# Eight lasting half-slots for landed weights: where a streaming-encoder kernel keeps its weight blocks

## The chip, the cores and the metric

One Trainium2 chip, all 8 cores, one program on each. A core computes one chunk of 64 tokens of the output and everything before it that this chunk depends on. The time is device microseconds of the slowest core.

## The reference

A trunk of two layers over x (1 x 512 x 1024, float32). Layer 0: half a SwiGLU FFN, a gated linear recurrence (RG-LRU), half a SwiGLU FFN. Then one key/value projection. Layer 1: half an FFN, attention of each 64-token chunk over its own and the previous chunk (16 heads, 2 key/value heads, sinks), half an FFN, final norm.

```python
h = h + 0.5 * swiglu(rmsnorm(h, ffn_norm[l, 0]), ffn_w_gu[l, 0], ffn_w_down[l, 0])
# layer 0
h = h + rg_lru_block(rmsnorm(h, mix_norm[0]), w_in, conv_w, conv_b, gate_w, gate_b, a_param, w_out)
# layer 1
h = h + swa_sink_attention(rmsnorm(h, mix_norm[1]), k_band, v_band, valid, w_q, sinks, w_o, pos)
h = h + 0.5 * swiglu(rmsnorm(h, ffn_norm[l, 1]), ffn_w_gu[l, 1], ffn_w_down[l, 1])
```

The FFN widths are 1024 to 2 x 2816 and 2816 to 1024, so the weights are most of what a core must read: 312 blocks of 128 x 1024 floats (512 KiB each), some 164 MB.

## The kernel before

**Stages.** The weights are laid out on the host as one stream of 312 blocks in the order of use. TensorE works through them in that order and raises the semaphore w_used by one for each:

- blocks 0 to 67: the first FFN on all 512 tokens (the recurrence needs them). Weights and activations are split into a rounded part (hi) and the rest (lo), and three matmuls take hi x hi, hi x lo and lo x hi (lines 1351 to 1353). A ring of four slots holds the split weights, w_hi and w_lo.
- blocks 68 to 87: the mixer. The eight XB blocks (68, 69, 74, 75, 77, 78, 80, 81) use the split ring too; YB blocks are the gate branch, GATE blocks the recurrence's gates.
- blocks 88 to 95: the output projection of the mixer, on the last 128 tokens (the "band").
- blocks 96 to 139: gate and up weights of the second FFN on the band, the band FFN. They are split again: ScalarE rounds a block into a head (round_band_weights, line 716), VectorE subtracts it and writes the rest over the landed block (rest_of_band_weights, line 1113). Four heads are in use in turn (band_head, line 453). Then blocks 140 to 161, its down projection.
- blocks 162 to 311: FFN on the chunk's 64 tokens, key/value blocks 206 and 207, down projection, Q (230 to 237), attention, O (238 to 245), and the last FFN (246 to 311). Each block is used as it landed.

**Places.** Memory for landed blocks is a set of places. RAW_PLACES (line 117) gives each a window: from which block on and until which block it may be used. raw_places gives each block in turn the place that has been free longest. Where a place had a block before, the load waits until that block is used or split (load on SyncE, line 472 on); where it is new, it waits for what stood there (LAST_IN_SLOT for the ring's slots: the last split block in each is 80, 81, 66, 67). SyncE issues all loads in block order, so a load that waits holds up all behind it. The places: early (9) and more (3) from the start; first (9) up to the mixer; act (8) and prefix (4) after the first FFN; hg (8) after block 81; slot0 to slot3; and last (1), from block 92 on.

In a slot lie two blocks of room, w_hi and w_lo. Before, w_hi of the four slots also holds the four band heads, so raw blocks lie in w_lo to the end and in w_hi of slots 2 and 3 until OUT (88) at most. raw_ring is the same memory under another name, as are raw_hg and raw_act.

**The projection's steps.** In projection 0 (blocks 88 to 95) ScalarE and VectorE run projection_step after each block and projection_end behind the last: copy of the sums to po, turning on TensorE (proj_turned), the addition to h_band (add_half), the band's own split (round_band_x, rest_of_band_x), and the sums of squares. The first four band heads are made in the same steps.

Of the kernel before, what the change touches and what calls it, by code (L numbers as in the profile page):

```python
# [20 lines left out]
P = 128  # L21
# [82 lines left out]
for t in range(2, DT):  # L104
# [6 lines left out]
BAND_SPLITS = [FFN[0] + n for n in range(GU_BLOCKS)]  # L111
HEAD_SLOTS = (0, 1, 2, 3)
VIEWS = (27568, 28864)
assert sorted(LAST_IN_SLOT[n] for n in HEAD_SLOTS)[-1] < OUT
# [77 lines left out]
def trunk_program(nc, x, params, weights, tables, out):  # L192
    with ExitStack() as ctx:
# [38 lines left out]
        with ExitStack() as part:  # L232
            w_hi = sb("w_hi", [P, RING, BLK], F32R, where=part)
            w_lo = sb("w_lo", [P, RING, BLK], F32R, where=part)
            hg_hi = sb("hg_hi", [P, DT * S], F32R, where=part)
            hg_lo = sb("hg_lo", [P, DT * S], F32R, where=part)
            act_hi = sb("act_hi", [P, DT * S], F32R, where=part)
            act_lo = sb("act_lo", [P, DT * S], F32R, where=part)
            lru_x = sb("lru_x", [P, 4, S], where=part)
            band_g = sb("band_g", [P, DT, BAND], where=part)  # L240
            th = sb("th", [P, 2, S], where=part)
            lru_r = sb("lru_r", [P, 4, S], where=part)
            lru_i = sb("lru_i", [P, 4, S], where=part)
            xpad = sb("xpad", [P, 2, CONV - 1 + S + 1], where=part)
            sb("after_xpad", [P, 184], where=part)
            raw_more = sb("raw_more", [P, 3, BLK], where=part)


        taken[0] = overlaid
        with ExitStack() as part:  # L250
            raw_ring = sb("raw_ring", [P, 2 * RING, BLK], where=part)
            raw_hg = sb("raw_hg", [P, 8, BLK], where=part)
            raw_act = sb("raw_act", [P, 8, BLK], where=part)
            raw_first = sb("raw_first", [P, 9, BLK], where=part)

        taken[0] = overlaid
        with ExitStack() as part:
            sb("before_products", [P, 24 * BLK], where=part)
# [3 lines left out]
            gu = sb("gu", [P, 2, 2, S], where=part)  # L262
            sqs = sb("sqs", [P, 2, BAND], where=part)
            sqd = sb("sqd", [P, 2, 2, CHUNK], where=part)
            last_rstd = sb("last_rstd", [P, 2, CHUNK], where=part)
            kv_tok = sb("kv_tok", [P, 2, KV_HEADS, HEAD], where=part)
            k_dup = sb("k_dup", [P, KV_HEADS, 2, HEAD], where=part)
            v_dup = sb("v_dup", [P, KV_HEADS, 2, HEAD], where=part)
            stat = sb("stat", [P, 2, 7, 4], where=part)
            score_scale = sb("score_scale", [P, 2], where=part)  # L270
            raw_last = sb("raw_last", [P, BLK], where=part)

        def rounded(at, size):

            n = int(at >= VIEWS[0])
            return rounded_views[n][:, at - n * VIEWS[0]:at - n * VIEWS[0] + size]
# [3 lines left out]
        q_tok = gu[:, 0, :, :].rearrange("p a s -> p (a s)")  # L280
        prob = gu[:, 1, :, :].rearrange("p a (u t) -> p a u t", t=BAND)
        prob_turned = silu_t[:, :, :].rearrange("p a (u t) -> p a u t", t=BAND)
# [3 lines left out]
        def raw(b):  # L286

            name, n = PLACE[b]
            if name == "early":
                return raw_early[:, n, :]  # L290
            if name == "prefix":
                return h[:, 2 * n:2 * n + 2, :].rearrange("p a s -> p (a s)")
            if name == "last":
                return raw_last[:, :]
            if name.startswith("slot"):

                slot = int(name[-1])
                return raw_ring[:, slot + (1 - n) * RING, :]
            return {"hg": raw_hg, "act": raw_act, "first": raw_first, "more": raw_more}[name][:, n, :]
# [141 lines left out]
        def band_rest(b):  # L441

            name, n = PLACE[b]
            if name == "prefix":
                at = address["h"] + n * BLK
            elif name.startswith("slot"):
                slot = int(name[-1])
                at = address["raw_ring"] + (slot + (1 - n) * RING) * BLK
# [24 lines left out]
        def _(sp):  # L473
            def load(b):
# [63 lines left out]
        def _(act):  # L538
# [68 lines left out]
            def first_tap(t):  # L607

                if t in (0, 2):
                    wait_left(act, t // 2)  # L610
                if t >= 4:
# [8 lines left out]
            def gate(hb, n):  # L620

                g, t = n // 2, 2 * hb + n % 2
                if hb < 2 and n % 2 == 0:
                    wait_left(act, 4 + 2 * g + hb)
                if t >= 4 and g == 0:
# [12 lines left out]
            def decay(t):  # L638

                if t == 0:  # L640
                    wait_left(act, 3)
                if t >= 2:
# [115 lines left out]
            def ffn(f):  # L758
# [30 lines left out]
                for b in range(FFN[f], PROJ[p][0]):  # L789
                    if b + 3 in BAND_SPLITS[len(HEAD_SLOTS):]:  # L790
                        round_band_weights(b + 3)
# [83 lines left out]
        def _(dve):  # L875
# [278 lines left out]
            def projection_step(p, i):  # L1154
# [60 lines left out]
            def ffn(f):  # L1215
# [3 lines left out]
                def drain_chunk(b):  # L1219
# [6 lines left out]
                    if f == 0:  # L1226
                        dve.wait_ge(g_drained, n + 1)
                        nc.vector.scalar_tensor_tensor(gu[:, c % 2, 0, 0:cols], bank[2 * (c % 2) + 1][:, 0:cols],
                                                       column, silu_t[:, c % 2, 0:cols], ALU.mult,
                                                       ALU.mult).then_inc(u_drained, 1)  # L1230
                    else:
                        nc.vector.tensor_scalar(gu[:, c % 2, 0, 0:cols], bank[c % BANKS][:, 0:cols], column,
                                                None, ALU.mult).then_inc(g_drained, 1)
# [14 lines left out]
                for b in range(FFN[f], PROJ[p][0]):  # L1248
                    if b + 3 in BAND_SPLITS[len(HEAD_SLOTS):]:
                        rest_of_band_weights(b + 3)  # L1250
# [88 lines left out]
        def _(pe):  # L1339
# [206 lines left out]
            def ffn(f):  # L1546
# [7 lines left out]
                def turn_products(c):  # L1554
# [10 lines left out]
                    for k in range(cols // P):  # L1565
                        mm = turn(bank[6 + c % 2][:, k * BAND:(k + 1) * BAND], gu[:, c % 2, 0, k * P:(k + 1) * P], BAND)
                    mm.then_inc(gu_turned, 1)
# [201 lines left out]
```

## Time and profile before

| | us |
|---|---|
| two runs | 786.98 and 887.03, median 837.0 |
| profiled execution, its own time | 785.45 |
| its span, slowest of 8 cores | 783.2 |
| TensorE matmul busy | 742.9 (95%) |
| VectorE, ScalarE, GpSimd busy | 314.3, 259.6, 165.5 |
| read from HBM by a core | 164.96 MB, 211 GB/s over the span |

The profile is of one execution. Its own time is what was clocked for it, its span what lies between a core's first and last instruction. "Issue" of a DMA is when SyncE's queue gives it out; "landing" is when its 16 parts have raised the semaphore. A stretch's DMA share is the mean busy share of the core's 16 DMA engines. "Idle before <- releaser" is the time in which an engine did nothing before an instruction and what ended it.

### The profile page before, as it was taken

To read this page: it belongs to the slowest core of one execution; us is meant where nothing else is said; L and a number is where in the kernel's file an instruction comes from. 1 tells how busy PE (TensorE), PEld (TensorE's weight loads), DVE (VectorE), ACT (ScalarE), POOL (GpSimd) and SP (SyncE) were. 2 spreads that over 40 slices of the span, in tenths; PEclk is the share of its full clock that TensorE was granted. 3 is DMA by queue.
4 is the path that set the end of the run, shared out by engine and by line. 5 is a ranking of instruction groups with operands and counts; after the bars stand their busy time and mean duration, and the time that the engine had idled before them with its cause. 6 is when DMAs were issued, how large, how long until landed. Compare 5 with 4: busy or idle time off the path is not lost.

```text
span 783.2 us, 8038 instructions; the slowest of 8 cores (779.8 to 783.2 us)
## 1 busy us (share of the span) xinstructions
PE 742.9 (95%) x3170; PEld 501.0 (64%) x3170; DVE 314.3 (40%) x434; ACT 259.6 (33%) x347; POOL 165.5 (21%) x80
## 2 busy tenths in 40 slices
PE   3899999999999999999999999999999999999774
PEld 2688788888888888878866644888443344632211
DVE  3753214433311333433667869987012113221101
ACT  4632223333221332334237685886000001310001
POOL 0074453554443544443100000000000000000000
PEclk9999999999999999999999999999999999999999
DMA  8993333323223220111792499999999999999994
GB/s 237 334 325 101 116 113 108 108 80 108 95 95 108 81 81 27 54 55 54 239 320 85 153 319 290 309 340 326 336 339 326 342 324 337 323 338 328 339 329 144
DMA packets 47604, 165.74 MB, mean 212 GB/s; under 512 B 6224, under 2 KB 6352, under 8 KB 47568
## 3 DMA queue, kind: packets, MB, share of 16 engines
q1 hardware_dynamic: 46320, 163.99, 63.3%
q10 hardware_dynamic: 1248, 1.25, 0.6%
q8 instruction: 25, 0.41, 0.2%
q14 instruction: 11, 0.09, 0.0%
HBM read 164.96 MB, written 0.26 MB: 211 GB/s over the span
## 4 chain that ended last, share of the span: by engine, by line
PE 84%; DMA 9%; DVE 3%; ACT 2%; issue 1%; SPq 1%; DVEq 0%; ACTq 0%
PE bank L1351 16%; PE bank L1353 16%; PE bank L1352 16%; PE bank L1398 8%; PE bank L1423 7%; PE bank L1437 5%; PE bank L1410 5%; DMA raw_early<-weights_dram 4%; PE bank L1467 3%; DMA raw_act<-weights_dram 2%; DMA raw_hg<-weights_dram 2%; PE bank L1441 2%; PE bank L1515 1%; PE bank L1516 1%; PE bank L1482 1%
## 5 line engine op out<-in xcount | busy, mean ns | idle before, releaser
L1351 PE MATMUL bank<-hg_hi,w_hi 128*128 128x512 f32 x416 | 164.7, 396 | 13.4 <-DVE w_lo L439 13.4
L1352 PE MATMUL bank<-hg_lo,w_hi 128*128 128x512 f32 x416 | 162.6, 391 | 0.0
L1353 PE MATMUL bank<-hg_hi,w_lo 128*128 128x512 f32 x416 | 162.5, 391 | 0.0
L1351 PEld LDWEIGHTS bank<-hg_hi,w_hi 128*128 128x128 f32 x416 | 78.6, 189 | 31.3 <-issue 12.9
L439 POOL TENSOR_TENSOR w_lo<-raw_early,w_hi 128x1024 fp32r<-128x1024 f32 x30 | 74.9, 2502 | 110.0 <-ACT w_hi L546 110.0
L1352 PEld LDWEIGHTS bank<-hg_lo,w_hi 128*128 128x128 f32 x416 | 78.5, 189 | 17.1 <-issue 1.0
L1353 PEld LDWEIGHTS bank<-hg_hi,w_lo 128*128 128x128 f32 x416 | 78.5, 189 | 16.5
L439 POOL TENSOR_TENSOR w_lo<-raw_first,w_hi 128x1024 fp32r<-128x1024 f32 (+1 forms) x27 | 62.7, 2324 | 77.7 <-ACT w_hi L546 77.7
L900 DVE TENSOR_TENSOR tmp<-bank,norms 128x512 f32<-128x512 f32 x44 | 30.2, 691 | 118.3 <-PE bank L1353 118.2
L1351 PE MATMUL bank<-act_hi,w_hi 128*128 128x512 f32 x176 | 68.7, 390 | 1.3 <-DVE act_lo L961 1.3
L1353 PE MATMUL bank<-act_hi,w_lo 128*128 128x512 f32 x176 | 68.5, 389 | 0.0
L1352 PE MATMUL bank<-act_lo,w_hi 128*128 128x512 f32 x176 | 68.5, 389 | 0.0
L519 POOL TENSOR_TENSOR rs<-mean_sq,minus_half 128x1 f32<-128x1 f32 x6 | 4.2, 701 | 264.6 <-DVE mean_sq L1182 252.4
L546 ACT ACTIVATE w_hi<-raw_early 128x1024 fp32r<-128x1024 f32 x37 | 38.7, 1053 | 60.0 <-PE bank L1353 55.1
L546 ACT ACTIVATE w_hi<-raw_first 128x1024 fp32r<-128x1024 f32 (+1 forms) x29 | 28.9, 998 | 68.9 <-PE bank L1353 68.9
L971 DVE SCALAR_TENSOR_TENSOR h<-bank,h 128x512 f32<-128x512 f32 x24 | 16.6, 692 | 85.4 <-PE bank L1353 85.4
L961 DVE TENSOR_TENSOR act_lo<-tmp,act_hi 128x512 fp32r<-128x512 f32 x22 | 42.7, 1941 | 17.4 <-ACT act_hi L593 17.4
L589 ACT ACTIVATE tmp<-tmp 128x512 f32<-128x512 f32 x22 | 14.0, 634 | 86.0 <-DVE tmp L900 86.0
L1351 PEld LDWEIGHTS bank<-act_hi,w_hi 128*128 128x128 f32 x176 | 33.0, 188 | 8.9 <-DVE act_lo L961 2.1
L1353 PEld LDWEIGHTS bank<-act_hi,w_lo 128*128 128x128 f32 x176 | 33.0, 188 | 7.0
L1352 PEld LDWEIGHTS bank<-act_lo,w_hi 128*128 128x128 f32 x176 | 33.0, 188 | 6.8
L1437 PE MATMUL bank<-w_hi,rounded_view 128*128 128x512 f32 (+1 forms) x96 | 36.2, 381 | 0.3 <-DVE rounded_view L1116 0.2
(248 smaller groups left out, 969.6 us busy)
## 6 DMA issues: line engine op xcount, KB each, us to landing
raw_early<-weights_dram SPq DMA_DIRECT2D x95, 512.0 KB, 11.6
raw_act<-weights_dram SPq DMA_DIRECT2D x53, 512.0 KB, 10.0
raw_hg<-weights_dram SPq DMA_DIRECT2D x48, 512.0 KB, 15.6
raw_more<-weights_dram SPq DMA_DIRECT2D x30, 512.0 KB, 13.6
raw_ring<-weights_dram SPq DMA_DIRECT2D x26, 512.0 KB, 14.4
h<-weights_dram SPq DMA_DIRECT2D x24, 512.0 KB, 15.0
raw_first<-weights_dram SPq DMA_DIRECT2D x22, 512.0 KB, 3.3
raw_first<-weights_dram SPq DMA_DIRECT2D x8, 384.0 KB, 17.0
```

Of the source, the lines that this page charges most:

```text
L439: unit.tensor_tensor(lo[:, cols], raw(b)[:, cols], hi[:, cols].bitcast(F32), ALU.subtract).then_inc(done, 1)
L546: nc.scalar.activation(weight_slot(n)[0][:, cols], raw(n)[:, cols], ACT.Copy).then_inc(w_rounded, 1)
L900: nc.vector.tensor_tensor(dst, bank[g % BANKS][:, :], rstd[:, :], ALU.mult).then_inc(drained, 1)
L961: nc.vector.tensor_tensor(actv_lo[:, t, :], tmp[:, 3, :], actv_hi[:, t, :].bitcast(F32), ALU.subtract).then_inc(act_split, 1)
L1351: nc.tensor.matmul(dst, hi, x_hi[:, k, :], start=(k == 0), stop=False)
L1352: nc.tensor.matmul(dst, hi, x_lo[:, k, :], start=False, stop=False)
L1353: mm = nc.tensor.matmul(dst, lo, x_hi[:, k, :], start=False, stop=(k == k_tiles - 1))
L1398: mm = nc.tensor.matmul(dst[n * CHUNK:(n + 1) * CHUNK, 0:cols], x[:, k, :], raw(b)[:, at:at + cols], start=(k == 0), stop=(k == DT - 1))
L1410: mm = nc.tensor.matmul(dst[n * CHUNK:(n + 1) * CHUNK, :], x[:, k0 + n, :], raw(b)[:, n * HALF:(n + 1) * HALF], start=(k0 == 0), stop=(k0 ...
L1423: mm = nc.tensor.matmul(dst[:, 0:cols], x[:, k, :], raw(b)[:, at:at + cols], start=(k == 0), stop=(k == k_tiles - 1))
L1437: nc.tensor.matmul(dst[:, 0:cols], band_x_hi[:, k, :], w[:, at:at + cols], start=(k == 0 and i == 0), stop=False)
L1467: mm = nc.tensor.matmul(gate_bank(hb, n)[:, :], raw(GATE[hb])[:, at:at + P], lru_x[:, (2 * hb + k) % 4, :], start=(k == 0), stop=(k == 1))
```

## The change

It makes both halves of all four slots lasting places, moves the band heads out of w_hi, and renames or merges small buffers.

```diff
-HEAD_SLOTS = (0, 1, 2, 3)
-VIEWS = (27568, 28864)
+HEAD_SLOTS = 4
+VIEWS = (19376, 8192, 16384, 13096)
...
-              "first": [(-1, until) for until in (LRU0 + 2, XB[2], LRU0 + 2, GATE[0], GATE[0], GATE[1],
-                                                  GATE[0], GATE[1], LRU0 + 2)],
-              "act": [(LRU0 - 1, N_BLOCKS)] * 8, "prefix": [(LRU0, N_BLOCKS)] * 4, "hg": [(XB[DT - 1], N_BLOCKS)] * 8,
-              "last": [(OUT + 4, N_BLOCKS)]} | {
-                  "slot" + str(n): [(LAST_IN_SLOT[n], N_BLOCKS)] + [(LAST_IN_SLOT[n], OUT)] * (LAST_IN_SLOT[n] < LRU0)
-                  for n in HEAD_SLOTS}
+              "first": [(-1, until) for until in (GATE[0], GATE[1], LRU0 + 2, GATE[0], GATE[1], GATE[0],
+                                                  LRU0 + 2, XB[2], LRU0 + 2)],
+              "act": [(LRU0 - 1, N_BLOCKS)] * 8, "prefix": [(LRU0, N_BLOCKS)] * 4, "hg": [(XB[DT - 1], N_BLOCKS)] * 8} | {"slot" + str(n): [(LAST_IN_SLOT[n], N_BLOCKS)] * 2 for n in range(RING)}
...
+            band_heads = sb("band_heads", [P, 3, BLK], F32R, where=part)
...
         def band_head(b):
-            return w_hi[:, HEAD_SLOTS[BAND_SPLITS.index(b) % len(HEAD_SLOTS)], :]
+            n = BAND_SPLITS.index(b) % HEAD_SLOTS
+            return band_heads[:, n, :] if n < 3 else rounded(address["po"], BLK)
...
-                elif place == "last":
-
-                    sp.wait_ge(y_product, len(Y_PIECES))
...
             def round_band_weights(b):
 
                 n = BAND_SPLITS.index(b)
-                if n >= len(HEAD_SLOTS):
-                    act.wait_ge(w_used, BAND_SPLITS[n - len(HEAD_SLOTS)] + 1)
+                if n >= HEAD_SLOTS:
+                    act.wait_ge(w_used, BAND_SPLITS[n - HEAD_SLOTS] + 1)
+                elif n < 3:
+                    act.wait_ge(conv_done, DT)
+                    act.wait_ge(lru_gated, DT)
+                    act.wait_ge(w_used, GATE[-1] + 1)
                 else:
-                    slot = HEAD_SLOTS[n]
-                    act.wait_ge(w_used, max([LAST_IN_SLOT[slot]] + [b for b in range(OUT) if PLACE[b] == ("slot" + str(slot), 1)]) + 1)
+                    act.wait_ge(proj_turned, 2)
...
-                if p == 0 and i in (0, 1, 2, 4):
-                    round_band_weights(BAND_SPLITS[min(i, 3)])
+                if p == 0 and i < 3:
+                    round_band_weights(BAND_SPLITS[i])
...
                 if p == 0:
                     round_band_x(1)
+                    round_band_weights(BAND_SPLITS[3])
...
-                if p == 0 and i in (1, 2, 3, 5):
-                    rest_of_band_weights(BAND_SPLITS[min(i - 1, 3)])
+                if p == 0 and 1 <= i < 4:
+                    rest_of_band_weights(BAND_SPLITS[i - 1])
...
                 if p == 0:
                     rest_of_band_x(1)
+                    rest_of_band_weights(BAND_SPLITS[3])
```

band_heads lies over lru_x and xpad of the recurrence; the fourth head lies in po, the projection's sums. The waits of ScalarE on the first places (wait_left) get other numbers, to match the new order of "first". The softmax buffers (prob, stat, score_scale) and k_dup move into the unused end of products, last_rstd into sqd, and gu loses the dimension in which prob lay.

SyncE, the loads of blocks 85 to 130, before (h is the prefix place; x8 means eight loads in a row):

```order
L496 DMA raw_act<-weights_dram 128x1024 x8
L496 DMA raw_ring<-weights_dram 128x1024
L496 DMA raw_early<-weights_dram 128x1024
L496 DMA h<-weights_dram 128x1024 x4
L496 DMA raw_early<-weights_dram 128x1024 x3
L496 DMA raw_more<-weights_dram 128x1024 x3
L496 DMA raw_early<-weights_dram 128x1024 x3
L496 DMA raw_ring<-weights_dram 128x1024
L496 DMA raw_early<-weights_dram 128x1024
L496 DMA raw_hg<-weights_dram 128x1024 x8
L496 DMA raw_ring<-weights_dram 128x1024 x2
L496 DMA raw_early<-weights_dram 128x1024
```

and with the change, blocks 85 to 124:

```order
L490 DMA raw_act<-weights_dram 128x1024 x8
L490 DMA raw_ring<-weights_dram 128x1024 x2
L490 DMA raw_early<-weights_dram 128x1024
L490 DMA h<-weights_dram 128x1024 x4
L490 DMA raw_early<-weights_dram 128x1024 x3
L490 DMA raw_more<-weights_dram 128x1024 x3
L490 DMA raw_early<-weights_dram 128x1024 x3
L490 DMA raw_ring<-weights_dram 128x1024 x2
L490 DMA raw_early<-weights_dram 128x1024
L490 DMA raw_hg<-weights_dram 128x1024 x8
L490 DMA raw_ring<-weights_dram 128x1024 x4
L490 DMA raw_early<-weights_dram 128x1024
```

At three points one, one and two more loads go to the ring. Further on, behind the next eight raw_act loads, raw_last and one raw_ring stood before, and two raw_ring stand now.

VectorE at the end of projection 0, before (rounded_view<-h,w_hi is the rest of a band weight block, rounded_view<-tmp,rounded_view the rest of half the band's activations):

```order
L1116 TENSOR_TENSOR rounded_view<-h,w_hi 128x1024 x3
L1116 TENSOR_TENSOR rounded_view<-raw_early,w_hi 128x1024
L1132 SCALAR_TENSOR_TENSOR h_band<-bank,h_band 128x512
L1137 TENSOR_TENSOR tmp<-h_band,vec 128x512
L1167 TENSOR_SCALAR po<-bank 128x512
L1123 TENSOR_TENSOR rounded_view<-tmp,rounded_view 128x512
L1132 SCALAR_TENSOR_TENSOR h_band<-bank,h_band 128x512
L1137 TENSOR_TENSOR tmp<-h_band,vec 128x512
L1123 TENSOR_TENSOR rounded_view<-tmp,rounded_view 128x512
L1147 TENSOR_REDUCE sqs<-sq 128x128 x2
L1116 TENSOR_TENSOR rounded_view<-raw_early,w_hi 128x1024 x2
```

and with the change:

```order
L1114 TENSOR_TENSOR rounded_view<-h,band_heads 128x1024 x3
L1130 SCALAR_TENSOR_TENSOR h_band<-bank,h_band 128x512
L1135 TENSOR_TENSOR tmp<-h_band,vec 128x512
L1165 TENSOR_SCALAR po<-bank 128x512
L1121 TENSOR_TENSOR rounded_view<-tmp,rounded_view 128x512
L1130 SCALAR_TENSOR_TENSOR h_band<-bank,h_band 128x512
L1135 TENSOR_TENSOR tmp<-h_band,vec 128x512
L1121 TENSOR_TENSOR rounded_view<-tmp,rounded_view 128x512
L1114 TENSOR_TENSOR rounded_view<-h,rounded_view 128x1024
L1145 TENSOR_REDUCE sqs<-sq 128x128 x2
L1114 TENSOR_TENSOR rounded_view<-raw_early,band_heads 128x1024 x3
```

The rest of the fourth band block (99) has gone from the fourth place to behind the second half of the band's rest. On ScalarE its head moves in the same way, from the row of the first heads to behind the second rounding of tmp, ahead of the last square.

## Rows read from the trace of the kernel before

**Rows 1.** The page's first line: span and cores.
```profile
span 783.2 us, 8038 instructions; the slowest of 8 cores (779.8 to 783.2 us)
```
**Rows 2.** Who waited for whom, TensorE, 700 to 783.2: total, times, longest.
```profile
PE bank L1410 <- DMA raw_hg<-weights_dram: 3.5, 8, 0.7
PE bank L1410 <- DMA raw_act<-weights_dram: 2.1, 5, 1.1
```
**Rows 3.** Timeline from 771 to the end: start, duration, engine and instruction.
```profile
772.18 2.40 PE L1410 MATMUL bank<-raw_act,products 128*64 128x512 f32 x8 [0.19 <-DMA raw_act<-weights_dram]
...
780.51 0.41 ACTq L869 DMA_DIRECT2D out_dram<-tmp  x1
```
**Rows 4.** Busy time by stretch; last three columns clock, DMA share, GB/s.
```profile
core 3: us, PE busy (x) PEld busy (x) DVE busy (x) ACT busy (x) POOL busy (x), PEclk, DMA share, GB/s
...
415.00:434.00 19.00, 19.00 (x68) 12.62 (x67) 14.48 (x21) 14.46 (x20) 0.00 (x0) 1.00 0.02 8
434.00:450.00 16.00, 16.00 (x61) 11.26 (x60) 12.51 (x22) 9.75 (x13) 0.00 (x0) 1.00 0.53 180
450.00:500.00 50.00, 47.76 (x156) 26.92 (x154) 40.16 (x56) 37.12 (x47) 1.47 (x1) 1.00 0.94 304
500.00:700.00 200.00, 198.49 (x893) 108.47 (x894) 72.08 (x114) 55.97 (x89) 2.68 (x5) 1.00 1.00 332
700.00:770.00 70.00, 56.89 (x258) 16.47 (x256) 7.33 (x14) 3.22 (x8) 0.00 (x0) 1.00 1.00 333
```
**Rows 5.** Timeline of SyncE's queue, 368 to 502: weight loads issued.
```profile
384.71 0.45 SPq L496 DMA_DIRECT2D raw_early<-weights_dram  x1
...
411.69 23.08 SPq L496 DMA_DIRECT2D raw_early<-weights_dram  x3
439.44 0.33 SPq L496 DMA_DIRECT2D raw_ring<-weights_dram  x1
...
444.88 5.13 SPq L496 DMA_DIRECT2D raw_hg<-weights_dram  x8
450.06 2.02 SPq L496 DMA_DIRECT2D raw_ring<-weights_dram  x2
...
494.57 3.13 SPq L496 DMA_DIRECT2D raw_more<-weights_dram  x3
```
**Rows 6.** Who waited for whom, SyncE's queue, 486 to 545.
```profile
SPq L496 <- PE bank L1441: 44.7, 40, 1.5
```
**Rows 7.** DMA issues: page; 486 to 500; 560 to 590; 600 to 650 (last: median us to landing).
```profile
raw_first<-weights_dram SPq DMA_DIRECT2D x22, 512.0 KB, 3.3
...
raw_early<-weights_dram SPq DMA_DIRECT2D x4, 512.0 KB, 7.0
raw_more<-weights_dram SPq DMA_DIRECT2D x3, 512.0 KB, 6.7
...
raw_act<-weights_dram SPq DMA_DIRECT2D x6, 512.0 KB, 8.0
...
raw_early<-weights_dram SPq DMA_DIRECT2D x8, 512.0 KB, 18.5
```
**Rows 8.** Timelines of VectorE, ScalarE and TensorE, 479 to 492.
```profile
479.50 1.22 DVE L1116 TENSOR_TENSOR rounded_view<-raw_early,w_hi 128x1024 fp32r<-128x1024 f32 x1
...
485.74 0.69 DVE L1123 TENSOR_TENSOR rounded_view<-tmp,rounded_view 128x512 fp32r<-128x512 f32 x1 [0.70 <-ACT rounded_view L731]
486.35 2.12 DVE L1147 TENSOR_REDUCE sqs<-sq 128x128 f32<-128x512 f32 x2
488.38 2.36 DVE L1116 TENSOR_TENSOR rounded_view<-raw_early,w_hi 128x1024 fp32r<-128x1024 f32 x2
...
485.62 0.62 ACT L755 ACTIVATE sq<-h_band 128x512 f32<-128x512 f32 x1
...
488.07 1.06 ACT L725 ACTIVATE w_hi<-raw_more 128x1024 fp32r<-128x1024 f32 x1
...
489.65 0.50 PE L1437 MATMUL bank<-w_hi,rounded_view 128*128 128x512 f32 x1 [0.25 <-DVE rounded_view L1116]
...
490.68 0.62 PE L1441 MATMUL bank<-w_hi,rounded_view 128*128 128x512 f32 x2
```
**Rows 9.** The chain that ended last: the band FFN's down projection begins.
```profile
548.37 6.87 PE bank L1423 x16
```

More of the change, by code:

```diff
@@ L238, in trunk_program @@
             act_lo = sb("act_lo", [P, DT * S], F32R, where=part)
+            raw_more = sb("raw_more", [P, 3, BLK], where=part)
+            lru_i = sb("lru_i", [P, 4, S], where=part)
+            band_g = sb("band_g", [P, DT, BAND], where=part)
+            lru_r = sb("lru_r", [P, 4, S], where=part)
+            th = sb("th", [P, 2, S], where=part)
             lru_x = sb("lru_x", [P, 4, S], where=part)
[L240 to L243, printed above, removed]
             xpad = sb("xpad", [P, 2, CONV - 1 + S + 1], where=part)
-            sb("after_xpad", [P, 184], where=part)
-            raw_more = sb("raw_more", [P, 3, BLK], where=part)
         taken[0] = overlaid
@@ L253, in trunk_program @@
             raw_act = sb("raw_act", [P, 8, BLK], where=part)
+            sb("before_first", [P, 3 * BLK], where=part)
             raw_first = sb("raw_first", [P, 9, BLK], where=part)
@@ L257, in trunk_program @@
         with ExitStack() as part:
-            sb("before_products", [P, 24 * BLK], where=part)
+            sb("before_products", [P, 27 * BLK], where=part)
             products = sb("products", [P, FT * BAND], where=part)
@@ L261, in trunk_program @@
             silu_t = sb("silu_t", [P, 2, S], where=part)
-            gu = sb("gu", [P, 2, 2, S], where=part)
+            gu = sb("gu", [P, 2, S], where=part)
             sqs = sb("sqs", [P, 2, BAND], where=part)
             sqd = sb("sqd", [P, 2, 2, CHUNK], where=part)
-            last_rstd = sb("last_rstd", [P, 2, CHUNK], where=part)
             kv_tok = sb("kv_tok", [P, 2, KV_HEADS, HEAD], where=part)
-            k_dup = sb("k_dup", [P, KV_HEADS, 2, HEAD], where=part)
             v_dup = sb("v_dup", [P, KV_HEADS, 2, HEAD], where=part)
-            stat = sb("stat", [P, 2, 7, 4], where=part)
-            score_scale = sb("score_scale", [P, 2], where=part)
-            raw_last = sb("raw_last", [P, BLK], where=part)
+            band_heads = sb("band_heads", [P, 3, BLK], F32R, where=part)
         def rounded(at, size):
-            n = int(at >= VIEWS[0])
-            return rounded_views[n][:, at - n * VIEWS[0]:at - n * VIEWS[0] + size]
+            n = max(n for n in range(len(VIEWS)) if sum(VIEWS[:n]) <= at)
+            at -= sum(VIEWS[:n])
+            return rounded_views[n][:, at:at + size]
         rope_a, rope_b = (rstd[:, n * HEADS * ROPE:(n + 1) * HEADS * ROPE].rearrange("p (n r) -> p n r", r=ROPE)
                           for n in range(2))
-        q_tok = gu[:, 0, :, :].rearrange("p a s -> p (a s)")
-        prob = gu[:, 1, :, :].rearrange("p a (u t) -> p a u t", t=BAND)
+        q_tok = gu[:, :, :].rearrange("p a s -> p (a s)")
+        own_end = FT * CHUNK
+        prob = products[:, own_end:own_end + BLK].rearrange("p (a u t) -> p a u t", a=2, t=BAND)
+        k_dup = products[:, own_end + BLK:own_end + BLK + 2 * BAND].rearrange("p (v a d) -> p v a d", v=KV_HEADS, a=2)
+        stat = products[:, own_end + BLK + 2 * BAND:own_end + BLK + 2 * BAND + 56].rearrange("p (a r n) -> p a r n", a=2, r=7)
+        score_scale = products[:, own_end + BLK + 2 * BAND + 56:own_end + BLK + 2 * BAND + 58]
+        last_rstd = sqd[:, 0, :, :]
         prob_turned = silu_t[:, :, :].rearrange("p a (u t) -> p a u t", t=BAND)
@@ L292, in raw @@
                 return h[:, 2 * n:2 * n + 2, :].rearrange("p a s -> p (a s)")
-            if name == "last":
-                return raw_last[:, :]
             if name.startswith("slot"):
-                slot = int(name[-1])
-                return raw_ring[:, slot + (1 - n) * RING, :]
+                return raw_ring[:, int(name[-1]) + n * RING, :]
             return {"hg": raw_hg, "act": raw_act, "first": raw_first, "more": raw_more}[name][:, n, :]
@@ L446, in band_rest @@
             elif name.startswith("slot"):
-                slot = int(name[-1])
-                at = address["raw_ring"] + (slot + (1 - n) * RING) * BLK
+                at = address["raw_ring"] + (int(name[-1]) + n * RING) * BLK
             else:
@@ L609, in first_tap @@
                 if t in (0, 2):
-                    wait_left(act, t // 2)
+                    wait_left(act, 6 + t // 2)
                 if t >= 4:
@@ L623, in gate @@
                 if hb < 2 and n % 2 == 0:
-                    wait_left(act, 4 + 2 * g + hb)
+                    wait_left(act, (0 if g else 3) + hb)
                 if t >= 4 and g == 0:
@@ L640, in decay @@
                 if t == 0:
-                    wait_left(act, 3)
+                    wait_left(act, 5)
                 if t >= 2:
@@ L789, in ffn @@
                 for b in range(FFN[f], PROJ[p][0]):
-                    if b + 3 in BAND_SPLITS[len(HEAD_SLOTS):]:
+                    if b + 3 in BAND_SPLITS[HEAD_SLOTS:]:
                         round_band_weights(b + 3)
@@ L1248, in ffn @@
                 for b in range(FFN[f], PROJ[p][0]):
-                    if b + 3 in BAND_SPLITS[len(HEAD_SLOTS):]:
+                    if b + 3 in BAND_SPLITS[HEAD_SLOTS:]:
                         rest_of_band_weights(b + 3)
```

7 lines of the change are left out of this document (3 added, 4 removed).

## The prediction

> **What bounds the kernel now.** I read the spans first. The slowest core takes 783.2 us, the quickest 779.8, all at full clock [rows 1], so one core stands for all. The profiled execution took 785.45 us: 783.2 of span and 2.25 around it. The two runs are 786.98 and 887.03; their median of 837.0 is a mean of two unlike numbers, and my sum is made against 785.45, near the 786.98.
>
> Then the end, backwards. In the last stretch TensorE waits before nearly every weight block for that block's own DMA [rows 2], and the last matmuls start 0.19 us after a landing at about 772; behind them lies a fixed tail of copies, turns and norm up to the output DMA at 780.51 [rows 3]. So the end is the landing of the last weight block plus a tail that the change doesn't touch. (The page's 95% busy for PE is no contradiction: PE was the limit in the first 500 us.)
>
> Then the weight stream, by stretches [rows 4]. From 500 to 770 us the DMA share is 1.00 at 332 to 333 GB/s: the stream is full, and nothing can be gained there. A block is 128x1024 f32, 524,288 bytes, so it costs 524,288/333 GB/s = 1.575 us of full stream. Before 500 it isn't full: from 415 to 434 it stands (8 GB/s), from 434 to 450 it carries 180, from 450 to 500 304 GB/s. Against 333 the three stretches leave 19 x 325 + 16 x 153 + 50 x 29 = 10,073 GB/s x us, about 10.1 MB or 19 blocks unused. The time of the end is therefore "500 us, and 1.575 us for each block not yet landed by then": what counts is how many blocks the kernel gets in before the stream is full for good.
>
> What holds the loads back there is room. The SP queue issues loads strictly in block order, each when the last block in its place has been used. It takes an early place at 384.71, then four prefix and more early places, and stops in the three issues of 411.69 (blocks 105 to 107, spread over 23.08 us); it takes the first ring place only at 439.44, the eight hg places at 444.88, one slot1 and one slot2 place from 450.06 [rows 5]. And while the band FFN runs, it waits 40 times for a TensorE release, 44.7 us in all [rows 6].
>
> **The change, part by part.** *Places.* Before, the places that stay in use to the end are 9 early, 3 more, 8 act, 4 prefix, 8 hg, 1 in each of the four slots, and one called last: 37. Block b waits for block b-37. Now each slot gives two and last is gone: 40, and block b waits for b-40. In the order of SP the new places are block 94 (slot3, second), 110 (slot0, second), 121 (slot1, second) and 123 (slot2, second, which before ended at the output projection); from block 129, where last stood, four extra become three. Block 94 goes into the stream at 384 us and pushes its idle stretch (415 to 434) back by one block; 110 goes out with 109 at 439.44 into a stretch with 0.53 share; 121 and 123 follow the hg loads from 450 on, into 304 of 333 GB/s. So three more blocks landed by 500 us are there to be had: 10.1 MB are free and 1.6 MB are asked for. 3 x 1.575 = 4.7 us off the end. Upper end 4 x 1.575 = 6.3, if the fourth place before block 129 counts too; lower end 0, if the stream in 450 to 500 is already all it can be and the early blocks are overtaken.
>
> The row shows 333 GB/s with all cores streaming. By the Trainium skill (HBM Reference, Specifications) the two cores of a pair share one memory domain, each getting about 358 GB/s when both stream. By that figure, an estimate, a block would cost 1.46 us and three 4.4; the row is lower, and the sum goes by the row.
>
> *Room in the queue.* A load alone takes 3.3 us to land (raw_first on the page). Loads issued from 486 to 500 take 6.7 to 7.0, those from 560 to 590 on the act places 8.0, and from 600 on 18.5 and more [rows 7]: the backlog is thin just where TensorE's releases set the pace, and thick later, when SP is held by the queue and not by room. So the lead has to be won by about 500 us, and it is kept.
>
> *The fourth band head.* Heads (the rounded parts of the band FFN's weights) leave w_hi for three blocks over lru_x and xpad, and every fourth goes to po. The first three keep their moment: their new waits (the convolution, the gated inputs, the last gate block) are over before the gates' last roots, behind which ScalarE reaches them anyway. Head 99 can't be made until po has been turned, so ScalarE rounds it behind round_band_x(1) and VectorE takes its rest behind rest_of_band_x(1), where before it was done in a pause (479.50, ahead of the first half's add) [rows 8]. VectorE in sequence now: rest of band x ends at 486.43; head 99 on ScalarE runs 485.62 to 486.68 (1.06 us, the rounding's duration), so VectorE waits 0.25; rest 99 takes 1.14 (pitch of the pair in the row at 488.38, 2.36 less overlap); then the two reductions as before. Rest 100 moves from 488.38 to 489.77, and TensorE's start on block 100 from 489.65 to about 491.0: +1.4 us. Block 99 itself is wanted 1.4 us ahead of the old end at 489.4, at 488.0, and ready at 487.8. Nothing gives the 1.4 back at once, as VectorE then runs close behind TensorE.
>
> Does a later TensorE cost the end anything? Not directly, for it waits for DMA there: PE is busy 56.89 of the 70 us from 700 to 770, so 13.1 us are spare [rows 4]; 4.7 earlier blocks and 1.4 later matmuls use 6.1 of them. It costs through the releases: block 140, the second of the three raw_more issues that begin at 494.57, went out at about 496 on the use of block 103 [rows 5]; now it goes out on the use of block 100, whose last matmuls end at 491.3 [rows 8], so at 492.7 with the 1.4. That is 3.3 us earlier rather than 4.7. Between the release (3.3) and the stream (4.7) I take 3.7, nearer to the release, because the loads of 486 to 500 still have some 3.5 us of backlog to lose but the stream runs less than full when it is thin (304 GB/s).
>
> *The rest at nothing.* Prob, stat, k_dup, score_scale and last_rstd change address, no instruction. The first places are renumbered: blocks 75 to 77 load earlier, while TensorE is the limit and their loads have over 60 us in hand; the waits of ScalarE and VectorE move with them to blocks that were taken long before. SP's wait for y_product goes with last. Uncovered, one such missed wait would cost what a rounding costs, 1 to 2 us of TensorE, which again reaches the end only through releases.
>
> Sum: 785.45 - 4.7 + 1.0 = 781.75, say 782.
>
> **The rivals.** *A, the places are hidden anyway.* For: the share is 0.94 from 450 to 500 already, and an engine that is busy can't take more; then only blocks 94 and 110 fill idle time. Against: 304 is 9% under 333. Time: 2 x 1.575 - 1.4 = 1.8 us off, 783.7; and if the band stage's delay eats the whole, 785.5.
> *B, four blocks count.* The fourth extra place exists until block 129, and the thinnest moment may lie before it, near 470 us, where TensorE's last gates hold the releases. Then 6.3 less nothing: 779.2. Against: block 129 and those behind it go by 40 places.
> *C, slower: the band stage becomes bound by its own splitting.* ScalarE (1.06) and VectorE (1.14 to 1.22) work per block against a release pace of 59/40 = 1.5 us. If the late head 99 leaves VectorE always behind (each of the chunks' drains then falls on TensorE), TensorE falls back by more than 1.4. The point from which it decides: the loads of 560 to 590 have 8.0 - 3.3 = 4.7 us of backlog and the three places are worth 3 x 1.72 = 5.2 (four projection blocks take 6.87 us [rows 9]), so a delay under 9.9 costs no more than the gain. With head and rest in series for all 44 blocks, 1.06 + 1.22 - 1.40 = 0.88 each, the delay is 39 us, 29 over that: 814. A milder 12 us gives 787.5. Against: four head buffers remain, so series working has no cause.
> *D, the change doesn't do what it says.* SP is in order: if block 94's extra place only moved the same stop, nothing is won. But the stop at 411.69 waits for a block's use, whichever number is loaded there. Time 785.5; part of A's low end.
>
> **How the numbers follow.** Forecast (2.5 to 5.5 us off) 0.62, its own range 780 to 783. A with D 0.2, B 0.1, C 0.08. A's and C's mild form reach 787.5, B's 779.2; executions differ by some 1.5 us among themselves (785.45, 786.98), so the range is 776 to 790. About 2% (16 us) is what a measurement of this kernel can tell from no change. The only case beyond it is C in full, 0.02; faster by 16 us would need ten blocks from three places, 0.02 for what I don't see. Within: 0.96.
>
> **What would show it.** In the changed kernel: two raw_ring issues in a row at 384 and 439, four from 450; a stretch 450 to 500 nearer to 333 GB/s; first use of block 100 about 1.4 us later; TensorE's first waits for a DMA some us later, and the last block's matmuls at about 768.5 with the same tail of 11.0 us (772.18 to 783.2). Wrong if: the stretch 434 to 500 moves no more bytes than before (A); the matmuls of the projection that begin at 548.37 [rows 9] come over 5 us later (C); or the rate in 500 to 770 is other than 332 to 333, which I hold fixed and of which 1% is 2.7 us.

## The result, and the profile after

The changed kernel runs in 0.9955 of the time of the kernel before (95% interval 0.9937 to 0.9973), 3.5 us less (2.1 to 5.0). The prediction's 782 against 785.45 is a ratio of 0.9956. The time on record is 800.57 us, the median of 12 executions; the kernel before gave 803.95 in that series. In eight of the twelve executions, two cores of one die show a granted clock of 0.94 to 0.96 and the time is 799.7 to 802.5 us, in the other four it is 781.7 to 784.5, and every ratio here compares executions of the second kind alone. The range of 776 to 790 doesn't hold 800.57. In a second series of six executions the changed kernel's median is 783.33 and the kernel before's 786.56, ratio 0.9956 (0.9943 to 0.9969). The profiled execution took 782.94, with a slowest core of 781.0.

Busy time by stretch on the slowest core, as in [rows 4] (core 3 there, core 2 here):

```profile
core 2: us, PE busy (x) PEld busy (x) DVE busy (x) ACT busy (x) POOL busy (x), PEclk, DMA share, GB/s
...
415.00:434.00 19.00, 19.00 (x70) 12.59 (x68) 14.16 (x21) 14.44 (x20) 0.00 (x0) 1.00 0.14 56
434.00:450.00 16.00, 16.00 (x62) 11.23 (x61) 12.54 (x21) 9.72 (x13) 0.00 (x0) 1.00 0.62 213
450.00:500.00 50.00, 46.56 (x148) 25.80 (x147) 38.92 (x55) 35.48 (x45) 1.47 (x1) 1.00 0.91 304
500.00:700.00 200.00, 198.50 (x891) 109.44 (x892) 73.18 (x115) 57.82 (x91) 2.68 (x5) 1.00 1.00 332
700.00:770.00 70.00, 59.62 (x276) 18.20 (x274) 8.08 (x15) 3.21 (x8) 0.00 (x0) 1.00 0.97 324
```

Before 500 us the stream carries 19 x 48 + 16 x 33 + 50 x 0 = 1,440 GB/s x us, 1.44 MB, more than in [rows 4]: 2.75 blocks. On these two cores it all comes in the early stretches, and 450 to 500 has 304 GB/s both times. But core 3 was one of the best there in the kernel before; core 1 of the same execution had 286:

```profile
core 1: us, PE busy (x) PEld busy (x) DVE busy (x) ACT busy (x) POOL busy (x), PEclk, DMA share, GB/s
450.00:500.00 50.00, 47.77 (x161) 27.85 (x160) 41.88 (x57) 36.93 (x45) 1.47 (x1) 1.00 0.92 286
```

Over all eight cores the stretch rises from a mean of 296 GB/s (286 to 305) to 304 (300 to 308), and by 500 us 2.3 blocks more have been moved. At 1.575 us each that is 3.6 us, for a measured gain of 3.5. From 450 to 500 TensorE is busy 1.2 us less. From 500 on the stream is full at the same 332 GB/s.

SyncE's queue, as in [rows 5]:

```profile
384.79 1.21 SPq L490 DMA_DIRECT2D raw_ring<-weights_dram  x2
...
412.24 23.08 SPq L490 DMA_DIRECT2D raw_early<-weights_dram  x3
439.99 0.80 SPq L490 DMA_DIRECT2D raw_ring<-weights_dram  x2
440.84 0.43 SPq L490 DMA_DIRECT2D raw_early<-weights_dram  x1
445.43 4.72 SPq L490 DMA_DIRECT2D raw_hg<-weights_dram  x8
450.20 4.14 SPq L490 DMA_DIRECT2D raw_ring<-weights_dram  x4
```

The new loads stand where the order has them: two to the ring, two, four. The stop of 23.08 us is as long as before, but one block more is through ahead of it.

The band's first weight blocks, as in [rows 8]; VectorE, ScalarE, TensorE:

```profile
486.28 0.69 DVE L1121 TENSOR_TENSOR rounded_view<-tmp,rounded_view 128x512 fp32r<-128x512 f32 x1 [0.70 <-ACT rounded_view L728]
487.23 1.23 DVE L1114 TENSOR_TENSOR rounded_view<-h,rounded_view 128x1024 fp32r<-128x1024 f32 x1 [0.26 <-ACT rounded_view L722]
488.37 2.06 DVE L1145 TENSOR_REDUCE sqs<-sq 128x128 f32<-128x512 f32 x2
490.36 3.48 DVE L1114 TENSOR_TENSOR rounded_view<-raw_early,band_heads 128x1024 fp32r<-128x1024 f32 x3
...
486.15 1.04 ACT L722 ACTIVATE rounded_view<-h 128x1024 fp32r<-128x1024 f32 x1
...
491.62 0.50 PE L1436 MATMUL bank<-band_heads,rounded_view 128*128 128x512 f32 x1 [1.46 <-DVE rounded_view L1114]
```

The late head costs what was worked out: VectorE waits 0.26 for it, its rest takes one place of 1.14, and TensorE waits 1.46 before block 100 where it waited 0.25 before.

The end, TensorE's waits from 700 on and the last steps, as in [rows 2, 3]:

```profile
PE bank L1409 <- DMA raw_early<-weights_dram: 2.7, 7, 0.7
PE bank L1409 <- DMA h<-weights_dram: 2.4, 4, 0.8
```

```profile
770.54 1.43 PE L1409 MATMUL bank<-raw_early,products 128*64 128x512 f32 x4
...
775.44 1.12 PE L1679 MATMUL bank<-sqs,ones 128*128 128x64 f32 x4 [1.58 <-DVE sqs L1145]
...
778.32 0.41 ACTq L867 DMA_DIRECT2D out_dram<-tmp  x1
```

TensorE waits for a block's DMA 23 times, the first time at 730 us, where before it was 29 times and from 722 us on: it has more to spare, and the end is still a landing. The output leaves at 778.32, 2.19 us before 780.51.

One core of one execution is a coarse measure here, because cores start apart (below). The following table, worked out from all the traces, takes for each core the time of an event less that of the same core in the kernel before, and then the mean of the eight: the use of blocks 20, 100 and 180 (when TensorE raises w_used for them), and the landing of blocks 150 and 311 (the last).

```
kernel             use 20  use 100  use 180  landing 150  landing 311   ratio to before (95%)
latehead            +0.09    +1.56    +1.56        +1.89        +1.85   1.0014 (1.0005, 1.0023)
places37            +0.24    +1.70    +1.78        +1.45        +1.52   1.0012 (1.0002, 1.0023)
changed kernel      +0.27    +1.72    +1.84        -3.24        -2.88   0.9955 (0.9937, 0.9973)
after_again         +0.34    +1.79    +1.93        -2.56        -3.44   0.9956 (0.9943, 0.9969)
headfree            +0.25    +0.24    +0.39        -4.22        -3.44   0.9936 (0.9920, 0.9951)
headfree_again      -0.02    -0.02    +0.12        -4.13        -4.19   0.9932 (0.9920, 0.9944)
delay               -0.28    +3.78    +3.91        -0.13        -0.86   0.9985 (0.9976, 0.9995)
late2               +0.22    +0.22    +0.36        -2.71        -2.66   0.9953 (0.9939, 0.9967)
free34              -0.07    -0.08    -0.24        +5.42        +5.39   1.0058 (1.0043, 1.0072)
delay170            -0.06    -0.05    +4.78        -4.33        -4.07   0.9932 (0.9917, 0.9947)
short4              -0.14    +1.31    +1.44        -3.29        -6.00   0.9909 (0.9894, 0.9923)
half6               +0.07    +1.52    +1.68        -2.95        -7.43   0.9892 (0.9875, 0.9910)
```

Up to block 98 a kernel's difference stays what it is at block 20, within 0.03 us: it is how its cores happened to start, and has to be taken off the other uses. Then block 100 is used 1.45 us later in the changed kernel and in latehead, 4.06 in delay and 0.00 in headfree. For the landings the table is left as measured; taking the start off moves none by more than 0.35 us.

The lead at block 150 and at the last block agree within 0.9 us wherever the bytes are the same: what is won or lost by block 150 stays to the end.

### The profile page after: what moved, and what is told of

Its sections match the earlier page's. It is cut to its first block, busy times and chain, and to the rows that moved or that the text cites. A ratio compares the mean times of both kernels' runs of the same rounds, so it can differ in the third digit from the quotient of the medians.

```text
span 781.0 us, 8041 instructions; the slowest of 8 cores (776.5 to 781.0 us)
## 1 busy us (share of the span) xinstructions
PE 742.4 (95%) x3170; PEld 503.0 (64%) x3170; DVE 314.2 (40%) x434; ACT 258.9 (33%) x347; POOL 165.7 (21%) x80
## 4 chain that ended last, share of the span: by engine, by line
PE 84%; DMA 9%; DVE 4%; ACT 1%; issue 1%; SPq 1%; DVEq 0%; ACTq 0%
PE bank L1350 16%; PE bank L1351 16%; PE bank L1352 16%; PE bank L1397 7%; PE bank L1422 7%; PE bank L1436 5%; PE bank L1409 5%; PE bank L1466 3%; DMA h<-weights_dram 3%; PE bank L1440 2%; DMA raw_act<-weights_dram 2%; DMA raw_ring<-weights_dram 2%; DMA raw_early<-weights_dram 2%; PE bank L1514 1%; PE bank L1515 1%
## 5 line engine op out<-in xcount | busy, mean ns | idle before, releaser
L1436 PE MATMUL bank<-rounded_view 128*128 128x512 f32 (+1 forms) x120 | 39.2, 377 | 0.0
## 6 DMA issues: line engine op xcount, KB each, us to landing
raw_early<-weights_dram SPq DMA_DIRECT2D x93, 512.0 KB, 10.6
```

What stands on the lines that cost most here:

```text
L1436: nc.tensor.matmul(dst[:, 0:cols], band_x_hi[:, k, :], w[:, at:at + cols], start=(k == 0 and i == 0), stop=False)
```

## The experiments

My theory after the result: the gain is room alone, and both the gain and the loss through the late head pass by the releases of TensorE in the band stage. Rivals: the gain is in the other parts (addresses, renumbered first places); the stream, not the releases, is the limit, so that the late head costs nothing.

**places37: the room taken back.**

```diff
-RAW_PLACES = {..., "more": [(-1, N_BLOCKS)] * 3,
+RAW_PLACES = {..., "more": [(-1, OUT)] * 3,
```

> The changed kernel with its three raw_more places given up at the output projection: 37 lasting places again, the late fourth head kept. Theory (the gain is room, and TensorE's 1.45 us of delay reaches the end through the releases): the lead of the changed kernel is lost, the last block lands 3.5 to 4.5 us later than in the changed kernel and 0.3 to 1.4 us later than in the kernel before; time 785.5 to 787. Rival (the gain is in the addresses and merged buffers, or in the early loads of blocks 75 to 77, not in room): as the changed kernel, about 782.

The whole gain is gone: 1.0012 of the kernel before, 0.57% or 4.5 us above the changed kernel (4.4 by the last landing), 1.5 us a place. The last block lands 1.52 us later than in the kernel before, a little over the 0.3 to 1.4 expected. What is left of the change (new addresses, merged buffers, blocks 75 to 77 loaded 15 to 21 us earlier) saves nothing. The rival falls.

**latehead: the late head alone, in the kernel before.**

```diff
-                if p == 0 and i in (0, 1, 2, 4):
-                    round_band_weights(BAND_SPLITS[min(i, 3)])
+                if p == 0 and i < 3:
+                    round_band_weights(BAND_SPLITS[i])
...
                     round_band_x(1)
+                    round_band_weights(BAND_SPLITS[3])
```

(and the same for the rests on VectorE)

> The kernel before with nothing but the fourth head (block 99) made late, behind the second half of the band's activations, as in the changed kernel; 37 places. Theory: block 100 is used 1.4 us later; the last landing 0.3 to 1.4 us later; time 785.8 to 786.9 against 785.45. Rival (backlog absorbs it): block 100 later by 1.4 us but the end within 0.3 us.

```profile
486.50 1.23 DVE L1117 TENSOR_TENSOR rounded_view<-raw_early,w_hi 128x1024 fp32r<-128x1024 f32 x1 [0.26 <-ACT w_hi L725]
487.64 2.08 DVE L1148 TENSOR_REDUCE sqs<-sq 128x128 f32<-128x512 f32 x2
...
490.90 0.50 PE L1439 MATMUL bank<-w_hi,rounded_view 128*128 128x512 f32 x1 [1.47 <-DVE rounded_view L1117]
```

(Timelines of VectorE and TensorE of latehead.) The same wait of 1.47 us, in a kernel with 37 places. The last block lands 1.85 us later, and the ratio is 1.0014, 1.1 us slower (0.4 to 1.8). The landing is above the expected 0.3 to 1.4. The delay isn't absorbed. latehead and places37 agree within their intervals, which says again that late head plus room is the whole change.

**headfree: 40 places without the late head.** The fourth head lies in silu_t for block 99 only, which is free once the scans are copied and isn't written before the first gates are drained.

```diff
-            return band_heads[:, n, :] if n < 3 else rounded(address["po"], BLK)
+            return band_heads[:, n, :] if n < 3 else rounded(address["silu_t" if b == BAND_SPLITS[3] else "po"], BLK)
...
-                    act.wait_ge(proj_turned, 2)
+                    act.wait_ge(lru_banded, DT)
...
+                if p == 0 and i in (0, 1, 2, 4):
+                    round_band_weights(BAND_SPLITS[min(i, 3)])
...
-                    round_band_weights(BAND_SPLITS[3])
```

> The changed kernel with the fourth band head in the memory of silu_t for its first use (block 99), made at its old moment in projection 0; 40 lasting places. Theory (releases): block 100 is used 1.4 us earlier than in the changed kernel, as before, and the last landing comes 0.8 to 1.4 us earlier; time about 781.5 where the changed kernel's profiled run has 782.9. Rival (the stream is the limit, and TensorE's delay is absorbed by the queue's backlog): block 100 is earlier but the last landing moves by less than 0.3 us.

```profile
473.86 1.06 ACT L722 ACTIVATE rounded_view<-h 128x1024 fp32r<-128x1024 f32 x1 [1.04 <-DVE sq L1042]
```

```profile
484.53 2.09 DVE L1144 TENSOR_REDUCE sqs<-sq 128x128 f32<-128x512 f32 x2
486.55 3.48 DVE L1113 TENSOR_TENSOR rounded_view<-raw_early,band_heads 128x1024 fp32r<-128x1024 f32 x3
```

```profile
487.81 0.50 PE L1434 MATMUL bank<-band_heads,rounded_view 128*128 128x512 f32 x1 [0.27 <-DVE rounded_view L1113]
```

(ScalarE, VectorE and TensorE.) The head waits 1.04 us for the last copy of the scans, in ScalarE's pause; the wait before block 100 is 0.27 again. The kernel beats both: 0.9936 of the kernel before. The last block lands 0.56 us earlier than in the changed kernel, where 0.8 to 1.4 were expected; by the ratios it is 1.5 us.

headfree_again and after_again run the two side by side on one chip.

> headfree once more, on the chip of after_again. Theory (TensorE's 1.45 us in the band stage pass on in full): 1.2 to 1.6 us under after_again. Rival (half absorbed): 0.7 us under it.

> The changed kernel itself, once more, for comparison on one chip with headfree_again. All theories: ratio to the kernel before 0.9937 to 0.9973.

0.9932 (0.9920, 0.9944) against 0.9956 (0.9943, 0.9969), medians 781.16 and 783.33: 1.9 us for an expected 1.2 to 1.6, with intervals that just touch. By the mean landing of the last block, over both pairs, it is 0.65 us, by that of block 150 it is 1.3. So the 1.45 us of TensorE pass on, but whether in full the two measures leave open.

**delay: more delay at the same place.**

```diff
+                        if b == FFN[0] + 3:
+                            keep_clock(10)
```

> The changed kernel with ten matmuls of the identity with 256 columns behind block 99 on TensorE, an added delay of about 4 us in the band stage (less what of it falls into the wait of 1.46 us before block 100, so some 2.5 to 3 us net). Theory (releases): the last landing comes 60 to 100% of the net delay later, 1.7 to 3 us; time 784.5 to 786. Rival (backlog absorbs it): under 0.5 us later. Rival C of the prediction (the stage stays behind): more than the delay.

```profile
488.24 4.48 PE L1481 MATMUL bank<-tab 128*128 128x256 f32 x20
492.37 0.59 PE L1436 MATMUL bank<-band_heads,rounded_view 128*128 128x512 f32 x1
```

(TensorE's timeline; the wait before block 100 is gone, the ten matmuls stand in its place. A matmul of 32-bit floats shows as two.) From block 100 on TensorE stands 4.06 - 1.45 = 2.6 us behind the changed kernel, as expected. The end comes 2.3 us later, by the ratio (0.9985 - 0.9955 = 0.30%) and by the landing (-0.86 against a mean of -3.16), or 2.9 by the landing with the start taken off. Here the delay passes on about whole. Rival C of the prediction is not seen: from block 100 (+3.78) to block 180 (+3.91) the stage falls back by only 0.13 us more.

**delay170: the same ten matmuls, 100 us later, in headfree.**

```diff
+                        if b == FFN[1] + 8:
+                            keep_clock(10)
```

> headfree with ten matmuls of the identity behind block 170 on TensorE, 4.3 us of added work in the second FFN of the chunk, where a load takes 9 to 19 us to land. Theory (releases count only while the queue is nearly empty, up to about 500 us): TensorE 4.3 us later there, last landing within 0.4 us of headfree, time within 0.1%. Rival (any delay of TensorE before the end passes on): 4 us later, as behind block 99.

```profile
597.09 4.58 PE L1479 MATMUL bank<-tab 128*128 128x256 f32 x20
```

(TensorE's timeline.) TensorE is 4.78 us late at block 180, and the last block lands where it does in headfree: -4.07 against -3.44 and -4.19; ratio 0.9932. The same work costs 2.3 us of the end at 488 us, where 2.6 of it reach TensorE's later work, and none at 597, where 4.7 do.

**free34: six places fewer.**

```diff
-"hg": [(XB[DT - 1], N_BLOCKS)] * 8
+"hg": [(XB[DT - 1], N_BLOCKS)] * 2
```

> headfree with two hg places instead of eight: 34 lasting places for 40. Theory (room is priced in TensorE's releases of the band stage, 1.40 to 1.5 us each): 6 x 1.40 to 1.5 = 8.4 to 9 us later than headfree, about 790. Rival (room is priced in the stream, 1.575 us a block, as the prediction's sum has it): 9.5 us later, 791. Rival (only the first few places count, the rest is hidden): within 4 us of headfree.

```profile
core 3: us, PE busy (x) PEld busy (x) DVE busy (x) ACT busy (x) POOL busy (x), PEclk, DMA share, GB/s
...
450.00:500.00 50.00, 47.75 (x162) 27.95 (x162) 41.88 (x57) 37.00 (x46) 1.47 (x1) 1.00 0.80 246
500.00:700.00 200.00, 197.04 (x882) 105.97 (x882) 69.47 (x112) 53.43 (x87) 2.68 (x5) 1.00 1.00 333
```

1.0058 against headfree's mean of 0.9934: 1.24%, 9.7 us, 1.6 a place; by the last landing (5.39 + 3.82)/6 = 1.5. From 450 to 500 the stream drops to 246 GB/s (mean of all cores 248, in headfree 310), and is full behind it as ever. Room has the same price from 34 to 40 places, so it wasn't used up at 37. The two theories of its unit, 1.4 to 1.5 by the releases or 1.575 by the stream, are too near for this run to part.

**late2: the same 40 places, two of them late.** The second places of slots 0 and 1 come into use from about block 134.

```diff
-[(LAST_IN_SLOT[n], N_BLOCKS)] * 2 for n in range(RING)
+[(LAST_IN_SLOT[n], N_BLOCKS), (LAST_IN_SLOT[n] if n > 1 else OUT + 7, N_BLOCKS)] for n in range(RING)
```

> headfree with the second places of slots 0 and 1 kept empty until the projection's last blocks: 38 places up to about block 134, 40 from there. Theory (the lead is decided at the narrowest point, which lies behind block 136, in TensorE's releases from 486 us on): no loss against headfree, last landing within 0.5 us of it. Rival (the idle stretches of the stream at 415 to 450 us have to be filled, as the prediction reasons; or the narrow point lies at 470 us, rival B): two blocks less, 2.8 to 3.2 us later than headfree.

Neither. Block 150 lands 2.71 us earlier than before where headfree has 4.2, and the ratio is 0.9953 against 0.9934: 1.2 to 1.5 us of the 2.8 to 3.2 that two blocks would be are lost, the other half is kept. (The intervals of the two ratios, 0.9939 to 0.9967 and 0.9920 to 0.9951, overlap; the landings say the same.) So there is no single narrow point: the thin stretch reaches from before block 134 to behind it, and room that comes late wins back a part.

**short4 and half6: the price of a byte at the end.** Both are the changed kernel with parts of some blocks of the last FFN not loaded. TensorE does the same work on whatever lay in that memory before, so their output is not the program's; only their time is of use.

```diff
+    if b in (252, 256, 260, 264):
+        return [slice(0, P)]
```

> The changed kernel with blocks 252, 256, 260 and 264 loaded only in their first 128 of 1024 columns (TensorE reads what lay there before in the rest, so this leaves 3.5 blocks of transfer out). Theory (from 500 us on the stream is full and sets the end): 3.5 x 1.575 = 5.5 us earlier than the changed kernel, about 777. Rival (TensorE has less slack at the end than its idle time shows): under 3 us earlier.

```diff
+    if b in (250, 252, 254, 256, 258, 260):
+        return [slice(0, HALF)]
```

> The changed kernel with the six blocks 250, 252 to 260 loaded only in their first half (512 of 1024 columns, rows of 2 KB; the other half is what lay there before): 3 blocks of transfer left out. short4 left 3.5 blocks out in rows of 512 bytes and gained 3.1 us where 5.5 were expected. Theory (the missing part was the price of its short rows): 3 x 1.575 = 4.7 us earlier than the changed kernel, about 778. Rival (something besides the stream holds the end back): 2.7 us earlier, as short4 had it per byte.

short4 missed: 2.8 us off by the mean landing (-6.00 against -3.16; 0.46%, 3.6 us, by the ratio) for 5.5. Its stretch 640 to 700 shows that it isn't TensorE that holds it: the stream itself carries less, 320 GB/s as the mean of all cores where the changed kernel has 331.

```profile
core 5: us, PE busy (x) PEld busy (x) DVE busy (x) ACT busy (x) POOL busy (x), PEclk, DMA share, GB/s
...
640.00:700.00 60.00, 58.50 (x290) 29.23 (x288) 15.06 (x44) 14.28 (x38) 1.09 (x2) 1.00 0.98 317
```

The packets say the same. Behind 500 us, over all cores, a packet of 4096 bytes took 195 ns on its DMA engine, and one of 512 bytes 72 ns, over a third of that for an eighth of the bytes. So a load of 64 KB in 512-byte rows costs, as an estimate from these two, 1.575 x 72/195 = 0.6 us of the stream, and by the time won 1.575 - 2.8/4 to 1.575 - 3.6/4 = 0.9 to 0.7, not the 0.2 of its bytes. half6, in rows of 2 KB (110 ns a packet), took 0.64% (5.0 us) by the ratio and 4.3 us by the landing (-7.43 against -3.16) for an expected 4.7. So the end is the stream's, at about 1.4 to 1.7 us a block.

## Why the prediction was wrong, and where it was right

**Where it failed: the time that the sum starts from.** The step is its first: "The two runs are 786.98 and 887.03; their median of 837.0 is a mean of two unlike numbers, and my sum is made against 785.45". In the series that gave 800.57 the kernel before has a median of 803.95, 18.5 us above that start, while the step from one to the other is 3.4 us between the medians and 3.5 by the ratio, for a forecast of 3.7. So the difference was sized well, and a time was made of it by adding it to one execution. The range of 776 to 790 came from the spread of 785.45 and 786.98; the 887.03 shown beside them was evidence that the kernel has other times, and was given no weight. Why the median of a series lies so far above its fastest executions, no experiment here asked: that stays open.

**Bound.** Right. The end is the landing of the last block plus a tail; half6 moves it by the bytes, delay170 shows that TensorE doesn't hold it.

**Room, 3 x 1.575 = 4.7.** Right, within what was measured. places37 gives 4.4 to 4.5 for three places, headfree 3.8 (landing) to 5.2 (ratio) in all. Rival A (hidden anyway) and D fall with places37 and free34; rival B (four count, 6.3) is not seen.

**"a stretch 450 to 500 nearer to 333 GB/s".** Hardly. The mean of the eight cores goes from 296 to 304 (306 in after_again), which is a third of the 2.3 blocks; the rest was moved ahead of 450. Room alone would give more, and the late head takes some back: headfree has 310 and headfree_again 313, latehead 291.

**The late head, +1.4 us on TensorE.** Right: a wait of 1.46 before block 100, means of +1.72 and +1.79 over all cores, of which 0.3 were there at block 20 already: 1.45.

**"Between the release (3.3) and the stream (4.7) I take 3.7", so 1.0 of 1.4 for the delay.** The release was worked out well: block 140 goes out 3.2 us earlier in the changed kernel and 4.6 in headfree (means of the eight cores, start taken off), for 3.3 and 4.7. The share of the delay that reaches the end is mis-sized, too small if anything. delay passes on 2.3 to 2.9 of 2.6, latehead 1.1 (ratio) to 1.85 (landing) of 1.46, headfree saves 1.5 and 1.9 (ratios) or 0.65 (landing) of 1.45. The reason given, that the loads issued from 486 to 500 have some 3.5 us of backlog to lose, is not borne out by delay. That the sum of -3.7 meets -3.5 so closely is in part luck, as the runs put the room anywhere from 3.8 to 5.2 and the delay from 0.65 to 1.9.

**Rival C's point, 9.9 us.** Wrong by its own mechanism. It held that a delay of TensorE up to 9.9 us costs no more than the gain; the 4.1 us by which TensorE in delay is behind headfree already take three quarters of it (0.9985 against 0.9934).

**The tail.** Not quite the same: the last matmuls on weights begin at 769.6 for a forecast of 768.5, and from the copy of po (772.00) to the end it is 9.0 us on the slowest core, where before 8.6 lay behind 774.61. That is scatter between cores and not the change: from the last landing to the end the mean of the eight is 10.6 us, and was 10.7 before.

## What to carry to other kernels

Where a weight stream is full to the end, ask at what moment it becomes full for good, and what holds it before that: there every buffer is worth one block of stream (1.5 us here), and of the time by which a consumer frees its buffers later a good part is added to the end, here from under a half to all of it, though the same consumer idles by the dozen of microseconds further on. When a buffer is taken for prefetch, check what was made early in it and is now made late, and look for memory that is free for that one use. And when two runs of a kernel lie 100 us apart, forecast the ratio, and let the range of the time hold both.

## What the runs showed of the hardware that was not expected

**The cores of a pair start apart, and stay so.** In each of the pairs 0 and 1, 2 and 3, 4 and 5, 6 and 7 one core lands its first weight block at 7.1 to 8.0 us and the other at 9.5 to 10.3 (kernel before), and the first matmul starts at 9.5 to 10.4 on the one and at 12.0 to 12.7 on the other. Who is first changes from execution to execution (core 2 before, core 3 after). The offset is 2.2 to 2.8 us at block 20 and 2.1 to 2.8 at block 180, and 1.1 to 2.8 in the spans. In eleven of the thirteen traces the slowest core is the one of its pair that started later, and cores of two executions compared one to one differ by up to 3.4 us. By the Trainium skill (HBM Reference, Specifications) the two cores of a pair share the bandwidth of one domain; no run here shows whether that is why one of them gets its first block later.

**The last small matmuls run at full clock on one core and near half on another.** In the changed kernel's slowest core the granted clock of 775 to 778 us is 0.58, in the kernel before 0.90 from 778 to 781, both after waits for other engines behind the last block:

```profile
775.00:778.00 3.00, 1.12 (x4) 0.93 (x4) 1.41 (x4) 1.58 (x3) 0.00 (x0) 0.58 0.00 0
```

The four matmuls with sqs take 1.12 us there and 0.66 before. Over just these four the granted clock is 0.52 and 1.00. It doesn't go with the kernel: within one execution they take 0.66 us on three of the eight cores and up to 1.12 on the others, before and after alike. So 0.4 us of a slowest core's time, an eighth of the whole gain, can come from this alone. What decides it is not shown.
